# Two norm gain vectors: one load of two rows spread over the partitions by TensorE, in place of two copies of 256 KB

### What is the reference?

```python
def reference(...):
    h = rmsnorm(x, norm_mix)
    z = h @ w_in                                   # 1024 -> 2048
    att = dilated_attention(q, k, v)               # 8 heads of 64, three dilations
    pooled = pool_mixer(zp, w_pool, pool_scale)    # 4 groups of 128
    x = x + concat(att, pooled) @ w_out
    hf = rmsnorm(x, norm_ffn)
    x = x + peer(hf, w_query, sub_keys, expert_u, expert_v)
    return rmsnorm(x, norm_final)

def peer(h, ...):
    q = (h @ w_query).reshape(..., 8, 2, 128)      # 8 heads, two halves
    sc = q . sub_keys                              # 128 keys for each half
    # the 16 best of each half, of their 256 sums the 16 best: expert_idx, softmax gates
    a = gelu(expert_u[expert_idx] . h) * gates
    return sum(a * expert_v[expert_idx])           # 16384 experts, rows of 1024 + 1024
```

### What was edited?

Both gains come as two rows (one for each half of the width) with a [2, 128] matrix of ones and zeros behind them, in one load of 9 KB. A matmul with that matrix on the left spreads the first gain into bank 1, from where DVE reads it, and later the second into bank 6, from where ACT copies it to `g_fin`. The two loads of 256 KB, and the wait of SyncE before the second, are gone.

```diff
+        gain_rows, o = at("gain_rows", [2, 2 * W + P], F32, o)
+        spread = gain_rows[:, 2 * W:]
@@ sync
                 if u == U_OUT + 3:
                     sp.dma_start(res[:], x_res).then_inc(res_in, 16)
-                    sp.dma_start(hf[:, 0:W], gain_ffn).then_inc(g_ffn_in, 16)
+                    sp.dma_start(gain_rows[:], gains).then_inc(gains_in, 16)
...
-            sp.wait_ge(o2_done, 2)
-            sp.dma_start(g_fin[:], gain_fin).then_inc(g_fin_in, 16)
@@ scalar
             for n in range(1, SLOTS):
                 query_out(n)
                 query_folded_out(n)
+            act.wait_ge(g_fin_spread, 1)
+            act.activation(g_fin[:], ps[:, QPT_BANK], ACT.Copy).then_inc(g_fin_out, 1)
@@ tensor, key_scores(n)
                 last.then_inc(qf_done, 1)
+                if n == 0:
+                    pe.wait_ge(gains_in, 16)
+                    pe.matmul(ps[:, 1], spread, gain_rows[:, 0:W], start=True, stop=True).then_inc(g_ffn_spread, 1)
                 pe.wait_ge(qpT_done, n + 1)
@@ tensor
             key_scores(3)
+            pe.matmul(ps[:, QPT_BANK], spread, gain_rows[:, W:2 * W], start=True, stop=True).then_inc(g_fin_spread, 1)
@@ vector
             dve.wait_ge(o2_done, 2)
-            dve.wait_ge(g_ffn_in, 16)
-            dve.tensor_tensor(hf[:, W:], o2[:], hf[:, 0:W], ALU.mult).then_inc(o2g_done, 1)
+            dve.wait_ge(g_ffn_spread, 1)
+            dve.tensor_tensor(hf[:, W:], ps[:, 1], o2[:], ALU.mult).then_inc(o2g_done, 1)
...
-            dve.wait_ge(g_fin_in, 16)
+            dve.wait_ge(g_fin_out, 1)
@@ host
-        "gain_ffn": f(np.repeat(g_ffn.reshape(2, W), OWN, axis=0)),
-        "gain_fin": f(np.repeat(g_fin.reshape(2, W), OWN, axis=0)),
+        "gains": f(np.concatenate([g_ffn.reshape(2, W), g_fin.reshape(2, W), np.repeat(np.eye(2, dtype=np.float32), OWN, axis=1)],
+                                  axis=1)),
```

More of the change, by code:

```diff
@@ L80, with block_program @@
 FIRST = [sum(GROUPS[:g]) for g in range(len(GROUPS))]
-def block_program(nc, keys_x, x_res, w_units, w_pool, sub_keysT, experts, gain_ffn, gain_fin, consts, att_consts, out):
+def block_program(nc, keys_x, x_res, w_units, w_pool, sub_keysT, experts, gains, consts, att_consts, out):
     ctx = ExitStack()
@@ L214, in block_program @@
         res_in = sem("res_in")
-        g_ffn_in = sem("g_ffn_in")
-        g_fin_in = sem("g_fin_in")
+        gains_in = sem("gains_in")
+        g_ffn_spread = sem("g_ffn_spread")
+        g_fin_spread = sem("g_fin_spread")
+        g_fin_out = sem("g_fin_out")
         w_in = [sem(f"w_in{r}") for r in range(RING + EXTRA)]
@@ L1133 @@
     nc = bacc.Bacc("TRN2", target_bir_lowering=False, num_devices=1)
-    names = ["keys_x", "x_res", "w_units", "w_pool", "sub_keysT", "experts", "gain_ffn", "gain_fin", "consts", "att_consts"]
+    names = ["keys_x", "x_res", "w_units", "w_pool", "sub_keysT", "experts", "gains", "consts", "att_consts"]
     aps = [nc.dram_tensor(n, in_maps[0][n].shape, F32, kind="ExternalInput").ap() for n in names]
```

### What does the profiler show before the change?

One profiled execution on the slowest core, in us unless ns is written; L12 is line 12 of the kernel. 1 busy time (PEld: TensorE's weight loads), 2 busy tenths in 40 slices (PEclk: granted clock), 3 DMA queues, 4 the chain that ended last, 5 costly groups with the idle time before them and its releaser, 6 DMA issues.

```text
span 289.8 us, 2618 instructions; the slowest of 8 cores (286.0 to 289.8 us)
## 1 busy us (share of the span) xinstructions
PE 193.8 (67%) x897; PEld 92.0 (32%) x897; DVE 173.4 (60%) x460; ACT 56.1 (19%) x119; POOL 93.6 (32%) x86
## 2 busy tenths in 40 slices
PE   8799899999880833576066452545576555699973
PEld 8795678875440510111011110111110111133221
DVE  2790998113595039888998469865454454453742
ACT  3441806410210172002200022000000000000032
POOL 0030593000176102178128422173234250382000
PEclk9999999999996685599669855595557555779998
DMA  6999999999899999999999999999999999999971
GB/s 162 320 323 354 325 348 335 349 334 349 296 276 308 335 337 342 345 327 337 339 344 339 343 342 339 334 332 346 326 352 331 338 339 326 352 329 335 309 261 38
DMA packets 14557, 92.69 MB, mean 320 GB/s; under 512 B 1616, under 2 KB 2128, under 8 KB 4432
## 3 DMA queue, kind: packets, MB, share of 16 engines
q0 software_dynamic: 9792, 67.11, 68.7%
q1 hardware_dynamic: 4608, 25.28, 26.2%
q10 hardware_dynamic: 144, 0.13, 0.1%
HBM read 92.26 MB, written 0.26 MB: 319 GB/s over the span
## 4 chain that ended last, share of the span: by engine, by line
DMA 43%; PE 25%; DVE 15%; another core or an unknown queue 4%; issue 4%; ACT 4%; POOL 3%; SPq 2%; POOLq 0%; DVEq 0%
DMA rows<-experts,idx 28%; DMA w_raw<-w_units 8%; DMA rows<-experts,half_idx 7%; DVE rows L1006 5%; PE ps L811 5%; PE ps L727 4%; POOL rows L431 3%; PE ps L689 3%; PE ps L621 2%; DVE diag L1021 2%; PE ps L622 2%; PE ps L623 2%; PE ps L662 1%; ACT a_gelu L539 1%
## 5 line engine op out<-in xcount | busy, mean ns | idle before, releaser
L811 PE MATMUL ps<-rows,diag 128*64 128x512 f32 x256 | 88.2, 821 | 76.2 <-DVE diag L1021 74.1
L423 POOL DMA_INDIRECT rows<-experts,idx x60 | 66.4, 1106 | 127.3 <-PE ps L811 85.9
L1006 DVE CUSTOM_DVE_ANT_0 rows<-rows,hf 128x1024 f32<-128x1024 f32 x64 | 77.2, 1222 | 42.5 <-DMA rows<-experts,idx 42.4
L811 PEld LDWEIGHTS ps<-rows,diag 128*64 128x64 f32 x256 | 19.7, 175 | 143.2 <-DVE diag L1021 110.0
L539 ACT ACTIVATE a_gelu<-a_dot,stat 128x2 f32<-128x2 f32 (+1 forms) x34 | 10.0, 295 | 137.9 <-DVE a_dot L1006 137.9
L1021 DVE TENSOR_SCALAR diag<-cst,a_gelu,gates 128x64 f32<-128x64 f32 x64 | 17.8, 349 | 13.6 <-ACT a_gelu L539 11.8
L802 PE MATMUL ps<-x,cst 128*128 128x512 f32 x32 | 17.2, 666 | 0.0
L431 POOL DMA_INDIRECT rows<-experts,half_idx x8 | 10.2, 1271 | 13.1 <-PE ps L811 11.2
L853 DVE TENSOR_TENSOR w_lo<-w_raw,w_hi 128x512 fp32r<-128x512 f32 x8 | 7.9, 1040 | 6.7 <-ACT w_hi L453 6.7
L621 PE MATMUL ps<-w_hi,x_hi 128*128 128x512 f32 x24 | 9.9, 414 | 0.0
L802 PEld LDWEIGHTS ps<-x,cst 128*128 128x128 f32 x32 | 5.9, 206 | 11.1 <-issue 11.1
(11 more groups left out here) (164 smaller groups left out, 250.7 us busy)
## 6 DMA issues: line engine op xcount, KB each, us to landing
w_raw<-w_units SPq DMA_DIRECT2D x14, 1024.0 KB, 21.4
w_more<-w_units SPq DMA_DIRECT2D x4, 1024.0 KB, 18.0
kx<-keys_x SPq DMA_DIRECT2D x3, 904.0 KB, 11.3
skT<-sub_keysT SPq DMA_DIRECT2D x1, 1024.0 KB, 21.1
rows<-experts,idx POOLq DMA_INDIRECT x60, 25.6
kx<-keys_x SPq DMA_DIRECT2D x1, 452.0 KB, 6.2
att_sb<-att_consts SPq DMA_DIRECT2D x1, 320.0 KB, 24.4
kx<-keys_x SPq DMA_DIRECT2D x1, 256.0 KB, 3.2
```

The lines of the kernel that those rows point to most:

```text
L423: pool.indirect_dma_start(rows[:, j % BUFS], None, experts, bass.IndirectOffsetOnAxis(ap=idx[:, j // TOPK, j % TOPK:j % TOPK + 1], axis=0) ...
L811: last = pe.matmul(ps[c * OWN:(c + 1) * OWN, 0], diag[:, g % DIAGS, i], rows[:, j % BUFS, D + c * W:D + (c + 1) * W], start=False, stop=j ...
L1006: dve.tensor_tensor_reduce(u, u, hf[:], 1.0, 0.0, ALU.mult, ALU.add, a_dot[:, j:j + 1]).then_inc(dots_done, 1)
```

### How long did it take before?

| | before |
|---|---|
| median of three runs | 291.76 us |
| profiled execution, the slowest core | span 289.8 us; the timed runs are 1.2 to 2.1 us above it |
| spans of the 8 cores | 286.0 to 289.8 us |
| PE, DVE, ACT, POOL busy | 67%, 60%, 19%, 32% of the span |
| DMA | 92.69 MB, mean 320 GB/s |
| gathers (software queue) | 9792 packets, 67.11 MB |
| weights, constants, gains (hardware queue) | 4608 packets, 25.28 MB |
| chain that ended last | DMA 43%, PE 25%, DVE 15% |

### What happened to the run time?

The kernel now needs 0.89% more time.

The changed kernel took 293.99 us (median of six runs), the kernel before 291.31 us beside it. The ratio is 1.0089, 95% interval 1.0067 to 1.0111: slower by about 2.6 us, and above the forecast range. One run at 305.28 us was disturbed and is not in the ratio.

The account below looks back on a forecast made before the run. Behind the key scores the kernel was taken as bound by expert-row gathers (67.11 of 92.69 MB). 291.76, plus 0.5 for the later start, less 0.1 for overlapping bytes, gave 292.2 us, range 290.6 to 293.3.

Parts of the forecast that it names:

- The removed bytes are worth almost nothing: Weight queue before the first gathers: 0.51 MB less, naively 1.5 us, gains almost none; engines just idle about 1.5 us longer.
- The first spread delays the first gather by 0.3 to 0.7 us: Key-score chain: spread matmul starts scores 0.4 us later, DVE's gain product waits; first gather slips, say 0.5 us.
- About 2 us more for ScalarE: Before the exponential's table load, ACT waits for the last scores and second spread: about 2 us more.
- The twelve gathers in flight keep the engines busy to about 119 us: Gather stretch: 12.6 MB in flight from 80 us hides the first free buffer's delay from about 108 to 110 us.
- The way to the other side: First gathers share engines with last weight loads: bytes worth 1.5 us against 0.5 lost, 290.8 us; chance of faster 0.22.

### Why was the prediction wrong?

The change took two 256 KB loads out of the weight stream and put two spreading matmuls on TensorE and one copy on ScalarE in their place. It was forecast at 292.2 us (range 290.6 to 293.3), no measurable difference; it took 293.99 us against 291.31, ratio 1.0089.

**The main cause** is that ScalarE waits for the last key scores and the second spread, and copies the gain, before it loads the table of the first exponential. That comes 2.4 us later relative to the copy before it (2.80 against 0.41 us). The first expert buffers come free later by it, the gathers in flight run out, and the DMA engines starve between 124 and 140 us. The slowest core moved 266 GB/s there instead of 334 to 348, about 3 us of work on a path that is bound by gathers. From the first gather to the fifteenth it was 46.46 us in the slowest core against 44.63 before: the 2.4 us of ScalarE, less the 0.56 us by which the first gather itself came later. In all the profiled kernels together, every core in which this time was 46.38 us or more moved only 290 to 309 GB/s from 116 to 140 us, and every core with 45.75 us or less 311 or more. That ScalarE's copy is the cause is shown by three things. With this copy alone moved behind the last gelu the kernel took 1.0028 times the time of before (interval 1.0004 to 1.0052), against 1.0089 and, on another chip, 1.0068 for the change as it is, and every core stayed at 316 GB/s or more. With the second gain alone spread, on the chip of that 1.0028, the holes came back (287 and 292 GB/s in the two cores with the latest exponential), at 1.0035. With the first alone spread the ratio was 1.0023, and 313 GB/s the lowest. The holes decide here more than the times: the changed kernel itself was not timed on the chip of these three, and the intervals of 1.0028, 1.0035 and 1.0023 overlap.

Point by point:

- *The removed bytes are worth almost nothing.* Right. With the two loads left out and nothing put in their place the kernel took 1.0002 times the time of before (0.9973 to 1.0030). From 76 to 80 us the DMA share fell from 0.74 to 0.49 in the slowest core, as the first gather waits for indices and not for bandwidth.
- *The first spread delays the first gather by 0.3 to 0.7 us.* Right in size: from the transposes of head 0 to the first maximum on DVE it was 1.64 us before (73.75 to 75.39), and 2.20 us after (73.05 to 75.25), 0.56 us more. Before (core 5) and after (core 1):

```profile
73.75 0.44 PE L762 MATMUL ps<-cst,q2p 128*128 128x128 f32 x2 [0.48 <-ACT q2p L507]
```

```profile
73.05 0.44 PE L766 MATMUL ps<-cst,q2p 128*128 128x128 f32 x2 [0.48 <-ACT q2p L509]
73.42 1.12 PE L770 MATMUL ps<-gain_rows 2*128 2x512 f32 x2
...
75.25 0.49 DVE L991 MAX8 topv<-ps 128x8 f32<-128x128 f32 x2
```

  The spread took 1.12 us, as the full 128-row matmul used as its price took 1.13: two rows are no cheaper than 128. The Trainium skill, "TensorE: Matmul & The Clock Gate", section "LDWEIGHTS (loading the stationary operand)", says of the weight load that the number of columns counts and not the contraction rows. The trace agrees: 0.29 us for the two loads of 2x128, 0.30 for those of 128x128.
- *About 2 us more for ScalarE.* Right in size: 2.4 us.
- *The twelve gathers in flight keep the engines busy to about 119 us, so ScalarE's delay is hidden, and the sum has nothing for it.* **This step failed.** The estimate of the backlog was fair, but it was held against the wrong event, the 13th gather (108 to 110 us). The first group frees only two buffers, and then VectorE spends 10 us on the picks of the next head. The event that counts is the 15th gather: at 121.66 us before, with 14 gathers that last until about 125 us and a gather needing some 2 us to begin to move data. The slack there was under 2 us, and the change moved this gather to 123.35 us, on another chip to 126.74 us. The term that the sum put at nothing was worth some 1.2 to 1.8 us, an estimate from the ratios 1.0068 and 1.0089 against 1.0028 with the copy moved, which come from different chips.
- *The way to the other side* was sought in a gain. The way to a real loss, the same queue running dry behind the second wait, was not considered, so the range ended too low.

What stays open: about 0.2 to 0.3% remain when the hole is closed (1.0023, with 1 still inside its interval, and 1.0028, with 1 just outside). The first spread's 0.5 us would be 0.2%. An attempt to move that spread behind the scores as well gave 1.0045. It delayed TensorE's later work, and the hole came back in one core (280 GB/s), but the core that ended last had none (333 GB/s), so the rest of that loss has no shown cause, and the two were not separated.

### What carries over to other kernels?

In a stretch bound by transfers, as here, a delay on another engine is hidden only as long as the queue has work. Test it against every refill, above all the one behind the longest pause between two releases of buffers, and not against the first one. The loads that ended before the transfer-bound phase could begin cost nothing that could be measured here (1.0002 without them); so there was nothing to win by putting work on the engines that release its buffers in their place. If such work is needed, put it where its engine has passed the last release that is tight: here the copy had 180 us of room and was put ahead of the one exponential that could not wait.

### What did the runs show of the hardware that was not expected?

- TensorE's clock fell early in three of the eight cores. Before, no core was granted less than 2.4 GHz between 7 and 89 us. After, cores 1, 3 and 5 fell to 1.2 GHz around 75 to 79 us, behind the spread. In core 5 after the granted clock was

```profile
74.00:76.00 2.00, 2.00 (x14) 1.09 (x14) 1.09 (x3) 0.40 (x2) 0.00 (x0) 0.93 0.89 307
76.00:78.00 2.00, 2.00 (x6) 0.39 (x6) 1.82 (x13) 0.30 (x1) 0.88 (x1) 0.50 0.35 143
78.00:80.00 2.00, 2.00 (x16) 1.23 (x14) 1.86 (x9) 0.29 (x1) 0.43 (x2) 0.72 0.50 111
```

  and the matmuls that put the tokens together took 2.05 us instead of 1.13, the second queries 4.40 instead of 3.67. It goes with the first spread: in the kernels that have it ahead of the score matmuls the clock fell between 74 and 84 us in 10 of 32 cores, with it behind them in 6 of 8, and in the kernels without it in none of 24. In what way the spread does it is open. The fall is not what opened the hole, as the changed kernel on another chip shows: of the two cores with the latest 15th gather one had it and one had not, and the one without had the lower bandwidth from 124 to 140 us (278 against 288 GB/s).
- In seven of the eight profiled executions the four cores of one die waited longer for the queries of head 2; in the eighth, with the copy and the first spread both moved, two of the four waited 11.3 and 7.6 us for those of head 1 instead. ACT waited 10.5 to 12.5 us for the queries of head 2 in cores 4 to 7 before, and 8.8 to 10.7 us in cores 0 to 3 after, against 4.2 us on the other die. Before, the first exponential ran at 93.2 to 94.6 us on one die and at 102.5 to 104.6 on the other, and that sets which cores sit at the edge of starvation: without the longer wait (cores 4 to 7 after, exponential at 96.3 to 98.9 us) the same 2.4 us caused no hole. The cause of the longer wait was not found.
